# Keys of two heads per stationary operand, scores a step ahead of the transposes, output weights split ahead of the heads

**Trace summary.** The page is one execution under the profiler, slowest core; times in us unless marked ns, Lnnn a source line. Parts: engine busy times, 40 slices in busy tenths (PEclk is TensorE's granted clock), DMA queues, the critical chain, the costliest instruction groups (busy, mean ns, idle before and its releaser), DMA issues.

```text
span 1493.5 us, 18372 instructions
## 1 busy us (share of the span) xinstructions
PE 1453.8 (97%) x6972; PEld 1209.2 (81%) x6972; DVE 1154.9 (77%) x939; ACT 986.6 (66%) x902; POOL 32.0 (2%) x74
## 2 busy tenths in 40 slices
PE   6889999999999999999999999999999999999997
PEld 6757888888897788888888888888888888888886
DVE  5575555544585578889888888888888888888997
ACT  5665444434565467777777777777777777777775
POOL 0000000000000030000000000000000000001000
PEclk9999999999999989999999999999999999999999
DMA  8313888555653269999999999999999999999993
GB/s 344 113 57 126 253 272 267 181 196 184 189 180 113 99 245 410 384 373 398 381 355 397 391 367 387 391 369 394 380 372 388 387 376 375 391 377 373 409 390 136
DMA packets 141409, 454.44 MB, mean 304 GB/s; under 512 B 10768, under 2 KB 11152, under 8 KB 141072
## 3 DMA queue, kind: packets, MB, share of 16 engines
q1 hardware_dynamic: 137232, 446.43, 80.8%
q0 software_dynamic: 1152, 4.19, 0.7%
q10 hardware_dynamic: 2944, 2.70, 0.5%
HBM read 438.61 MB, written 14.68 MB: 304 GB/s over the span
## 4 chain that ended last, share of the span: by engine, by line
PE 91%; DVE 5%; ACT 1%; issue 1%; DMA 0%; ACTq 0%; DVEq 0%
PE bank L253 28%; PE bank L255 28%; PE bank L254 28%; DVE w_lo L218 2%; PE bank L2093 2%; ACT w_hi L211 0%; DVE cqv L792 0%; PE bank L2050 0%; PE bank L1534 0%; PE bank L1120 0%; PE bank L1514 0%; DVE hnT_lo L345 0%; PE bank L2038 0%; DVE hn L319 0%; PE bank L1529 0%
## 5 line engine op out<-in xcount | busy, mean ns | idle before, releaser
L218 DVE TENSOR_TENSOR w_lo<-w_raw,w_hi 128x2048 fp32r<-128x2048 f32 (+1 forms) x407 | 931.3, 2289 | 231.4 <-ACT w_hi L211 230.7
L211 ACT ACTIVATE w_hi<-w_raw 128x2048 fp32r<-128x2048 f32 (+1 forms) x407 | 778.7, 1914 | 323.4 <-PE bank L255 319.2
L253 PE MATMUL bank<-w_hi,xT_hi 128*128 128x512 f32 x896 | 351.3, 392 | 0.4 <-DVE w_lo L218 0.4
L255 PE MATMUL bank<-w_hi,xT_lo 128*128 128x512 f32 x896 | 349.0, 389 | 0.0
L254 PE MATMUL bank<-w_lo,xT_hi 128*128 128x512 f32 x896 | 348.7, 389 | 0.0
L253 PEld LDWEIGHTS bank<-w_hi,xT_hi 128*128 128x128 f32 x896 | 168.2, 188 | 35.4 <-DVE w_lo L218 1.5
L255 PEld LDWEIGHTS bank<-w_hi,xT_lo 128*128 128x128 f32 x896 | 168.2, 188 | 35.3
L254 PEld LDWEIGHTS bank<-w_lo,xT_hi 128*128 128x128 f32 x896 | 168.3, 188 | 34.0
L253 PE MATMUL bank<-w_hi,hT_hi 128*128 128x512 f32 x448 | 176.4, 394 | 0.0
L255 PE MATMUL bank<-w_hi,hT_lo 128*128 128x512 f32 x448 | 174.7, 390 | 0.0
L254 PE MATMUL bank<-w_lo,hT_hi 128*128 128x512 f32 x448 | 174.5, 389 | 0.0
(11 more groups left out here) (296 smaller groups left out, 1200.7 us busy)
## 6 DMA issues: line engine op xcount, KB each, us to landing
w_raw<-in_moe_w_gate SPq DMA_DIRECT2D x112, 1024.0 KB, 7.1
w_raw<-in_moe_w_up SPq DMA_DIRECT2D x112, 1024.0 KB, 7.2
w_raw<-in_moe_w_down SPq DMA_DIRECT2D x112, 1024.0 KB, 6.8
w_raw<-in_hgrn_w_in SPq DMA_DIRECT2D x16, 1024.0 KB, 5.3
w_raw<-in_ffn_w_gate SPq DMA_DIRECT2D x14, 1024.0 KB, 7.1
w_raw<-in_ffn_w_up SPq DMA_DIRECT2D x14, 1024.0 KB, 7.4
w_raw<-in_ffn_w_down SPq DMA_DIRECT2D x14, 1024.0 KB, 4.9
routed<-zero SPq DMA_DIRECT2D x11, 512.0 KB, 9.8
```

The source lines that it names most:

```text
L211: nc.scalar.activation(w_hi[:, c % SPLIT, 0:n], w_raw[:, c % RAW, 0:n], ACT.Copy).then_inc(hi_ready, 1)
L218: nc.vector.tensor_tensor(w_lo[:, c % SPLIT, 0:n], w_raw[:, c % RAW, 0:n], w_hi[:, c % SPLIT, 0:n].bitcast(F32), ALU.subtract).then_inc(lo ...
L253: nc.tensor.matmul(o, a[0], b[0], start=start, stop=False)
L255: return nc.tensor.matmul(o, a[1], b[0], start=False, stop=stop)
```

**Old kernel.**

- time, median of 3 runs: 1498.9 us (1498.25 to 1500.97)
- the profiled execution: 1495.29 us, span 1493.5 us
- TensorE busy: 1453.8 us, 97% of the span
- VectorE busy: 1154.9 us, 77%
- ScalarE busy: 986.6 us, 66%
- mean granted TensorE clock: 0.993
- attention from the first key matmul to the start of the output projection: 49.3 to 109.2 us of the span

**Reference program.**

```python
def mla_mixer(hn, cos, sin, w_in, q_norm_g, w_q_up, kv_norm_g, w_kv_up, w_o):
    proj = hn @ w_in
    c_q, c_kv, k_r = ...                       # 384, 256, 32 columns
    q = (rms_norm(c_q, q_norm_g) @ w_q_up).reshape(B, S, 16, 64 + 32)
    qn, qr = q[..., :64], apply_rope(q[..., 64:], ...)
    kr = apply_rope(k_r, cos, sin)             # one for all heads
    kv = (rms_norm(c_kv, kv_norm_g) @ w_kv_up).reshape(B, S, 16, 64 + 64)
    kn, v = kv[..., :64], kv[..., 64:]
    o = causal_latent_attention(qn, qr, kn, kr, v)   # softmax((qn kn + qr kr) / sqrt(96)) v, by head
    return o @ w_o
```

**Modification.** The key/value chunks are split into a layout that has the keys of all heads first and the values behind them. So 128 stationary columns hold the keys of two heads, and 48 matmuls make the keys where 96 did; ScalarE copies the two halves of the rows apart. The value products read contiguous columns, in the order of the weight chunks, and release each chunk on its own. Two of the three output chunks that were split in quarters are split whole, before the value copies (ScalarE) and before the query copies (VectorE). The query copies are shared: even groups on VectorE, odd ones on ScalarE. In the head loop the scores of head i+3 are issued before the transposes of head i.

```diff
@@ -201,6 +201,15 @@
         def width(c):
             return chunks[c].shape[1] * chunks[c].shape[2] if c < C_MOE else CW
 
+        def by_head(tile, j, c):
+            whole = tile[:, j, 0:width(c)]
+            return whole.rearrange("p (h a n) -> p h a n", h=HEADS, a=2) if C_KVUP <= c < C_O else whole
+
+        def layout(tile, j, c):
+
+            whole = tile[:, j, 0:width(c)]
+            return whole.rearrange("p (a h n) -> p h a n", h=HEADS, a=2) if C_KVUP <= c < C_O else whole
+
         def split_hi(c, base=0, turn=0):
 
 
@@ -208,15 +217,15 @@
             nc.scalar.wait_ge(raw_loaded[c % RAW], turn + 16 * (c // RAW + 1))
             if c >= SPLIT:
                 nc.scalar.wait_ge(chunk_used, base + (c - SPLIT + 1))
-            nc.scalar.activation(w_hi[:, c % SPLIT, 0:n], w_raw[:, c % RAW, 0:n],
+            nc.scalar.activation(layout(w_hi, c % SPLIT, c), by_head(w_raw, c % RAW, c),
                                  ACT.Copy).then_inc(hi_ready, 1)
 
         def split_lo(c, base=0):
 
             n = width(c)
             nc.vector.wait_ge(hi_ready, base + (c + 1))
-            nc.vector.tensor_tensor(w_lo[:, c % SPLIT, 0:n], w_raw[:, c % RAW, 0:n],
-                                    w_hi[:, c % SPLIT, 0:n].bitcast(F32),
+            nc.vector.tensor_tensor(layout(w_lo, c % SPLIT, c), by_head(w_raw, c % RAW, c),
+                                    layout(w_hi, c % SPLIT, c).bitcast(F32),
                                     ALU.subtract).then_inc(lo_ready, 1)
 
 
@@ -500,7 +509,7 @@
             v_done = sem("v_done")
             v_copied = sem("v_copied")
             qT_done = sem("qT_done")
-            qT_copied = sem("qT_copied")
+            qT_copied = [sem("qT_copied_dve"), sem("qT_copied_act")]
             score_done = sem("score_done")
             masked = sem("masked")
             max_ready = sem("max_ready")
@@ -618,14 +627,17 @@
                     nc.scalar.activation(q_sb[:, 0, n * HALF:(n + 1) * HALF], bank[2 * n][:, :], ACT.Copy,
                                          scale=rstd[:, 0:1]).then_inc(q_copied, 1)
 
-                for u in range(HEADS // 2):
+                split_hi(C_O)
+                for u in range(HEADS // 4):
                     act.wait_ge(kn_done, u + 1)
-                    nc.scalar.activation(kT[0:NOPE, 2 * u:2 * u + 2, :],
-                                         bank[6 + u % 2][0:NOPE, :].rearrange("p (a s) -> p a s", a=2),
-                                         ACT.Copy).then_inc(kn_copied, 1)
-                    if 2 <= u < 6:
-                        split_hi_quarter(C_O, u - 2)
+                    for a in range(2):
+
+                        nc.scalar.activation(kT[0:NOPE, 4 * u + a:4 * u + 4:2, :],
+                                             bank[6 + u % 2][a * NOPE:(a + 1) * NOPE, :].rearrange(
+                                                 "p (b s) -> p b s", b=2),
+                                             ACT.Copy).then_inc(kn_copied, 1)
                 nc.scalar.activation(warm[:, 1:2], warm[:, 0:1], ACT.Exp)
+                split_hi(C_O + 1)
                 for g in range(4):
                     if g < 3:
                         act.wait_ge(v_done, g + 1)
@@ -638,7 +650,7 @@
                     act.wait_ge(qT_done, u + 1)
                     nc.scalar.activation(qT[:, 2 * u:2 * u + 2, :],
                                          bank[4 + u % 2][0:QD, :].rearrange("p (a s) -> p a s", a=2),
-                                         ACT.Copy).then_inc(qT_copied, 1)
+                                         ACT.Copy).then_inc(qT_copied[1], 1)
 
                 def exp_act(i):
                     act.wait_ge(max_ready, i + 1)
@@ -659,7 +671,7 @@
                     nc.scalar.activation(hnT_hi[:, u, :], bank[4 + u % 2][:, 0:SEQ], ACT.Copy
                                          ).then_inc(oT_hi_ready, 1)
 
-                for u in range(HEADS // 2 - 1):
+                for u in (1, 3, 5):
                     qT_act(u)
                 exp_act(0)
                 qT_act(HEADS // 2 - 1)
@@ -667,8 +679,8 @@
                 exp_act(2)
                 for i in range(HEADS):
                     probT_act(i)
-                    if 0 <= i - SPLIT_AT < 8:
-                        split_hi_quarter(C_O + 1 + (i - SPLIT_AT) // 4, (i - SPLIT_AT) % 4)
+                    if 0 <= i - SPLIT_AT < 4:
+                        split_hi_quarter(C_O + 2, i - SPLIT_AT)
                     if i + 3 < HEADS:
                         exp_act(i + 3)
                     if i % 2 == 0 and i >= 2:
@@ -777,8 +789,8 @@
                     if t + 1 < TT:
                         dve_link(last)
                 last.then_inc(q_roped, 1)
-                for j in range(4):
-                    split_lo_quarter(C_O, j, j + 1)
+                split_lo(C_O)
+                split_lo(C_O + 1)
 
                 def mask_dve(i):
 
@@ -817,9 +829,19 @@
                                             hnT_hi[:, u, :].bitcast(F32), ALU.subtract
                                             ).then_inc(oT_lo_ready, 1)
 
-                for i in range(2):
-                    mask_dve(i)
-                    max_dve(i)
+                def qT_dve(u):
+                    dve.wait_ge(qT_done, u + 1)
+                    nc.vector.tensor_copy(qT[:, 2 * u:2 * u + 2, :],
+                                          bank[4 + u % 2][0:QD, :].rearrange("p (a s) -> p a s", a=2)
+                                          ).then_inc(qT_copied[0], 1)
+
+                for u in (0, 2, 4):
+                    qT_dve(u)
+                mask_dve(0)
+                max_dve(0)
+                qT_dve(6)
+                mask_dve(1)
+                max_dve(1)
                 for i in range(-1, HEADS):
 
                     if i + 1 < HEADS:
@@ -830,9 +852,8 @@
                         probs_dve(i + 1)
                     if i + 3 < HEADS:
                         max_dve(i + 3)
-                    if 0 <= i - SPLIT_AT < 8:
-                        c, j = divmod(i - SPLIT_AT, 4)
-                        split_lo_quarter(C_O + 1 + c, j, 3 * (1 + c) + j + 1)
+                    if 0 <= i - SPLIT_AT < 4:
+                        split_lo_quarter(C_O + 2, i - SPLIT_AT, i - SPLIT_AT + 1)
                     if i % 2 and i >= 3:
                         o_dve(i // 2 - 1)
                 o_dve(HEADS // 2 - 1)
@@ -907,29 +928,29 @@
 
                 chunk_here(C_KVUP + 1)
                 pe.wait_ge(cT_lo_ready, 3)
-                for u in range(HEADS // 2):
+                for u in range(HEADS // 4):
                     if u == 1:
                         pe.wait_ge(krT_ready, 1)
                     if u >= 2:
-                        pe.wait_ge(kn_copied, u - 1)
-                    for a in range(2):
+                        pe.wait_ge(kn_copied, 2 * (u - 1))
+                    for b in range(2):
                         for k in range(N_KVUP):
-                            wk = weights(C_KVUP + k, 0, (2 * u + a) * P, (2 * u + a + 1) * P, 0)
-                            last = mm3(bank[6 + u % 2][:, a * SEQ:(a + 1) * SEQ], wk,
+                            n0 = (4 * u + 2 * b) * NOPE
+                            wk = weights(C_KVUP + k, 0, n0, n0 + 2 * NOPE, 0)
+                            last = mm3(bank[6 + u % 2][:, b * SEQ:(b + 1) * SEQ], wk,
                                        (cT_hi[:, 3 + k, :], cT_lo[:, 3 + k, :]), k == 0, k == N_KVUP - 1)
                     last.then_inc(kn_done, 1)
 
                 pe.wait_ge(q_copied, 6)
-                for t in range(TT):
-                    for n in range(2):
-                        for k in range(N_KVUP):
-                            wv = [x[:, (C_KVUP + k) % SPLIT, n * 1024:(n + 1) * 1024].rearrange(
-                                "p (a b) -> p a b", a=8)[:, :, NOPE:NOPE + VD] for x in (w_hi, w_lo)]
-                            last = mm3(bank[2 * t + n][:, :].rearrange("p (a b) -> p a b", a=8),
-                                       tok(cT, 3 + k, t), wv, k == 0, k == N_KVUP - 1)
-                        if (t, n) != (1, 1):
-                            last.then_inc(v_done, 1)
-                last.then_inc(chunk_used, 2)
+                for k in range(N_KVUP):
+                    for t in range(TT):
+                        for n in range(2):
+                            n0 = HEADS * NOPE + n * HALF
+                            last = mm3(bank[2 * t + n][:, :], tok(cT, 3 + k, t),
+                                       weights(C_KVUP + k, 0, n0, n0 + HALF, 0), k == 0, k == N_KVUP - 1)
+                            if k == N_KVUP - 1 and (t, n) != (1, 1):
+                                last.then_inc(v_done, 1)
+                    last.then_inc(chunk_used, 1)
                 def scores(i):
 
                     if i >= 3:
@@ -965,7 +986,7 @@
                 pe.wait_ge(q_roped, 1)
                 for u in range(HEADS // 2):
                     if u >= 2:
```

(7 more changed lines are left out.)

**Effect.** Change in run time: -0.82%.

| | before | after |
|---|---|---|
| time, median | 1498.6 us (1497.8 to 1501.0) | 1486.6 us (1484.8 to 1488.8) |
| ratio, 95% interval | | 0.9918 [0.9904, 0.9932] |
| the profiled execution | 1495.29 us, span 1493.5 us | 1488.76 us, span 1487.0 us |

The kernel became 12.0 us faster by the medians, 0.8%. The forecast was 1491.1 us with a lower end of 1487.5 us.

What follows compares the result with a forecast made beforehand. TensorE, busy almost without a break outside the attention, was taken to carry any shift of the attention's end to the kernel's end. -5.8 + 1.3 - 3.3 = -7.8 us from 1498.9 us gave 1491.1 us, range 1487.5 to 1495.2 us.

Steps and rivals of the forecast that it cites:

- Key stage: Key multiplies on TensorE: half of the 96 steps of 0.12 us go from 11.6 us, -5.8 us.
- Regrouped splits of the key/value weights: Splits ahead of the key stage: if twice as long, 8.5 us, plus 4.3 us exposed output splits, 1503.9 us; slower: chance 0.04.
- Stage between the first query transpose and the first probability transpose: Ahead of the head loop, 7.9 us: a whole output split delays the first copies about 1.4 us, +1.3 us.
- Head loop: Attention's turns per head: nine shorten by 0.32 us, four with a quarter split by 0.1 us, about -3.3 us.
- The start of the sum: Whole kernel before the change: taken as 1498.9 us, from which the forecast's terms were subtracted.

Runs made afterwards that it cites:

- the first comparison: The changed kernel against the kernel before, as first measured: 1486.6 us against 1498.6 us, ratio 0.9918.
- the later comparison: The changed kernel, unaltered, run again beside more executions of the kernel before: 1488.0 us against 1496.7 us, ratio 0.9932.
- filled kernel: 11 extra matmuls in TensorE's idle time ahead of the key stage, result overwritten: 1496.8 us in the kernel before, 1486.3 us in the changed kernel.

**Why the prediction was wrong.**

The main cause of the gain is as forecast in kind: half of the key matmuls go, and TensorE no longer waits in the head loop for scaled probabilities before it issues the next scores. The size failed: the head loop gave 4.95 us where the forecast had 3.3 us, and 3 us of the 12.0 us of the first comparison have no place that a run shows. At the full clock the key stage fell from 11.6 to 6.0 us (-5.6 us), and the loop from 34.75 to 29.8 us (-4.95 us). With the old order put back into the changed kernel alone, it took 1493.7 instead of 1488.0 us; with the order alone changed, the kernel before went from 1496.1 to 1493.2 us; with the keys alone changed, to 1492.6 us. The time, 1486.6 us, fell below the range of 1487.5 to 1495.2 us. Point by point:

- **Key stage, -5.8 us forecast.** Right: -5.6 us wherever the clock was full (5.96 and 5.98 us for 48 matmuls, where 96 took 11.6 us). In the changed kernel's first profile the stage took 8.6 us, since the granted clock was 0.64 there.
- **Regrouped splits of the key/value weights, the way to a slower kernel.** They were feared at twice the time and cost nothing: 1.92 us each on ScalarE, 2.29 and 3.93 us on VectorE, in both kernels.
- **Stage between the first query transpose and the first probability transpose, +1.3 us forecast.** Nearly right: 9.57 us instead of 7.96 us, +1.6 us, by the wait that was named, a whole split on ScalarE (1.93 us) and then on VectorE (2.29 us) ahead of the first query copy. TensorE idled 1.40 us for that copy, where the forecast had about 1.4 us and the kernel before has 0.29 us. That is luck in part: a function table load of ScalarE (1.28 us), which the forecast does not name, stands ahead of the split in this chain, and without it the wait would be about 0.3 us, by an estimate from these durations.
- **Head loop, -3.3 us forecast. This is the term that was mis-sized: it measured -4.95 us.** Of the 13 turns with scores, nine were given 0.32 us and four 0.1 us each. The ordinary turn was right: 1.98 us against a forecast 2.0 us. Three things were left out. The scores of one head now go ahead of the first transposes, where TensorE was waiting anyway, so the thirteenth turn has none: 1.27 us instead of 2.31 us, -1.0 us where 0.3 us was counted. The first turn has no value products yet and fell to the 1.5 us that VectorE needs, -0.8 us where 0.3 us was counted. And turns with a quarter split do not all stay at 2.3 us: in the changed kernel the four measured 1.98, 2.10, 2.11 and 2.64 us. VectorE's own round of work takes 1.5 us, 2.1 us with a quarter split and 2.4 to 2.65 us with a quarter split and the subtraction of an output pair. Of the 1.65 us that the term lacked, the thirteenth turn makes 0.7, the first 0.45 and the others 0.5 us.
- **The quarter splits moved out of the loop.** With the new order alone the loop took 31.3 us; with half of the quarters moved out as well, 29.8 us. The stage ahead of it took 8.0 us with the new order alone and 9.6 us in the changed kernel. So moving them, together with the sharing of the query copies, gives 1.5 us in the loop and costs 1.6 us ahead of it: about nothing in all. In the old order it is a loss: the stage took 9.7 us there too, and the loop gives back 0.2 us by an estimate that takes half clock out of two turns. The sharing of the query copies was not measured by itself.
- **The start of the sum, 1498.9 us.** With the loop's term put right the forecast would still not reach the measured time. The terms at the full clock, -5.6, +1.6 and -4.95 us, make -9.0 us. From 1498.9 us they give 1489.9 us, inside the range but 3.3 us over the measured time; from the 1496.1 and 1496.7 us that 23 and 17 further executions of the kernel before gave, they give 1487.1 and 1487.7 us, beside 1488.0 us measured for the changed kernel in one of these comparisons. The forecast treated three executions as the kernel's time, although its profile showed 1495.3 us. Yet in the first comparison the kernel before measured 1498.6 us, so the 3 us there are not explained by a wrong start alone; why that comparison has them stays open.

Single executions differ by up to 5 us, and they go with the mean granted clock. In the later comparison the changed kernel took 1484.8 and 1485.1 us at 0.994 and 1488.8 to 1489.7 us at 0.990 and 0.991; the 40 later executions of the kernel before had medians of 1495.6 us at 0.993 and 1498.4 us at 0.990. Stretches of half clock (1.2 GHz instead of 2.4 GHz) fall on different parts of the attention in different executions: on the key stage in one trace of the changed kernel, and on the stretch before it, the key stage and the query transposes in another. The Trainium skill, TensorE: Matmul & The Clock Gate, Part 1: The HAM clock gate, says that the chip's watch of TensorE's activity runs free and is not reset when a kernel starts, so that the same kernel differs from run to run. The traces agree that it differs: the same program had 8.6 us in the key stage once and 7.5 us another time. Eleven matmuls put into the 2.7 us of idle time ahead of the key stage changed the time of the kernel before by nothing (1496.8 against 1496.1 us): its trace had half clock elsewhere. That stage had the full clock in the one trace of each filled kernel, but also in three of the six traces without the filling, so it isn't shown that the filling kept it there.

With the scores behind the transposes, TensorE stood still for 0.3 to 0.4 us in nearly every turn, though the queries and keys of the next head were there and the bank for its scores was free; with the scores ahead of them, such waits inside the loop fell from 5.3 to 0.7 us. The Trainium skill, TensorE: Matmul & The Clock Gate, Part 2: What happens when you issue a matmul, says that only loads of stationary operands are pulled ahead while the matmuls stay in program order. The runs agree: no scores were issued ahead of a waiting transpose until the program had them there.

What stays open: the first comparison has 12.0 us (10.2 to 14.4 us by the ratio), of which the attention's stages at the full clock account for 9.0 us, and the later one 8.7 us by the medians and 7.8 to 12.6 us by the ratio. Behind the attention the traces of the changed kernel gain 0.3 to 0.6 us, so the rest isn't there. The clock of the first comparison's executions of the kernel before is known only for the profiled one, so that half clock made them slow is argued and not shown; nor can a difference between chips be told apart from it. Both traces of kernels with the old keys and the old order also had a stretch of half clock in the recurrence near 471 us (granted 0.57 for 4 us), worth about 1.5 us, which none of the six traces with a part of the change had; whether that is chance isn't settled.

```profile
471.00:475.00 4.00, 4.00 (x20) 3.28 (x20) 1.57 (x7) 1.11 (x6) 0.00 (x0) 0.57 0.00 0
```

**What to carry to other kernels.**

When one engine runs a fixed order, work whose inputs are long there belongs ahead of work that waits for another engine; count what this does to the first and last turns too, not only to the one in the middle. A multiply stage whose stationary columns are half thrown away can be halved by regrouping the weights where they are split anyway; here the regrouping cost nothing. And before a forecast is given a range of 4 us, see whether the executions of the kernel before, the profiled one among them, agree that well, and what their granted clock was.

**What the hardware showed that was not expected.**

Stretches of half clock come to the attention of this kernel, where TensorE is busy most of the time, and where they fall differs between executions. In the traces they last 3.5 or 7.0 us. Each began during or soon after a wait of TensorE of over 1 us: behind the 1.6 us near 33 us, in the 2.7 us ahead of the keys, behind the 1.4 us for the first query copy, and in the old loop's first or second turn, at its second long wait (1.1 us, after one of 1.3 or 1.9 us). The same waits stand in traces that kept the full clock there, so a wait alone doesn't decide it. None began in the later turns, which have 0.3 to 0.4 us of idle time each. The stretches cost 1.2 us in the loop, where a turn went from 2.31 to 3.55 us, 1.5 us in the key stage (7.5 instead of 6.0 us), and 2.6 us there when the clock stayed low for 7.0 us (8.6 us).

The largest share of half clock lies elsewhere: all eight traces have 13.7 to 17.2 us of it between 508 and 536 us, around the expert router, where TensorE waits 2.0, 0.6 and 1.8 us for VectorE. The stretch from 500 to 550 us in the kernel before and in the changed kernel:

```profile
500.00:550.00 50.00, 45.55 (x222) 39.36 (x221) 32.59 (x60) 24.93 (x30) 14.69 (x26) 0.86 0.46 161
```

```profile
500.00:550.00 50.00, 45.52 (x215) 39.50 (x214) 34.08 (x60) 27.53 (x31) 12.71 (x26) 0.83 0.52 189
```

The kernel with the faster keys but the old loop ran at a mean granted clock of 0.990 against 0.9917 for the kernel before, and by the medians showed 3.5 us of the 5.6 us that it saves at the full clock.
